# Differential attention: softmax factors by VectorE, one transposition a block

**Profiler page.** One profiled execution on the slowest core, in us unless ns is written; L12 is line 12 of the kernel. 1 busy time (PEld: TensorE's weight loads), 2 busy tenths in 40 slices (PEclk: granted clock), 3 DMA queues, 4 the chain that ended last, 5 costly groups with the idle time before them and its releaser, 6 DMA issues.

```text
span 1747.2 us, 26421 instructions
## 1 busy us (share of the span) xinstructions
PE 1582.5 (91%) x10854; PEld 1317.7 (75%) x10854; DVE 1076.8 (62%) x1634; ACT 705.0 (40%) x1058; POOL 58.8 (3%) x52
## 2 busy tenths in 40 slices
PE   5998989889889999999989989999999888778892
PEld 4887767667677888888867877878799666778882
DVE  5741544545548955755768998364775445667765
ACT  5323323332334333333345223224444345347773
POOL 0000000000000000000000000000000000222221
PEclk9999889898899999999989999999999999689996
DMA  6220000000141222222322222223244202569885
GB/s 236 97 97 1 2 2 2 2 2 26 56 162 49 97 96 97 97 96 97 106 87 73 96 95 79 92 97 132 73 138 152 72 25 104 197 209 358 316 313 214
DMA packets 37829, 189.71 MB, mean 109 GB/s; under 512 B 4304, under 2 KB 4432, under 8 KB 24400
## 3 DMA queue, kind: packets, MB, share of 16 engines
q1 hardware_dynamic: 30672, 167.08, 27.2%
q0 software_dynamic: 4864, 16.78, 2.6%
q10 hardware_dynamic: 2176, 4.19, 0.7%
HBM read 175.46 MB, written 12.58 MB: 108 GB/s over the span
## 4 chain that ended last, share of the span: by engine, by line
PE 76%; DVE 12%; DMA 5%; ACT 4%; issue 2%; POOL 0%; SPq 0%; DVEq 0%; POOLq 0%; ACTq 0%
PE acc L473 19%; PE acc L474 18%; PE acc L475 18%; DMA raw<-wstream 4%; PE acc L733 3%; PE mb L733 2%; PE mb L612 2%; DVE CA L2419 2%; PE mb L602 2%; DVE wl L1953 1%; PE mb L548 1%; PE acc L1038 1%; PE acc L1103 1%; ACT wh L1240 1%; PE mb L604 1%
## 5 line engine op out<-in xcount | busy, mean ns | idle before, releaser
L473 PE MATMUL acc<-XH,wh 128*128 128x512 f32 x1008 | 397.4, 394 | 5.8 <-DVE wl L1953 4.9
L474 PE MATMUL acc<-XL,wh 128*128 128x512 f32 x1008 | 392.9, 390 | 0.0
L475 PE MATMUL acc<-XH,wl 128*128 128x512 f32 x1008 | 392.9, 390 | 0.0
L1253 ACT ACTIVATE wh<-raw 128x2048 fp32r<-128x2048 f32 x99 | 189.4, 1915 | 245.1 <-DMA raw<-wstream 245.1
L1953 DVE TENSOR_TENSOR wl<-raw,wh 128x2048 fp32r<-128x2048 f32 x99 | 226.0, 2287 | 71.6 <-ACT wh L1253 68.8
L473 PEld LDWEIGHTS acc<-XH,wh 128*128 128x128 f32 x1008 | 189.6, 188 | 48.1 <-DVE wl L1953 5.8
L474 PEld LDWEIGHTS acc<-XL,wh 128*128 128x128 f32 x1008 | 189.7, 188 | 41.0 <-issue 2.2
L475 PEld LDWEIGHTS acc<-XH,wl 128*128 128x128 f32 x1008 | 189.7, 188 | 40.0
L1274 ACT ACTIVATE ev<-acc 128x512 f32<-128x512 f32 x146 | 85.7, 598 | 219.5 <-PE acc L475 198.8
L1941 DVE TENSOR_TENSOR wl<-raw,wh 128x1024 fp32r<-128x1024 f32 x96 | 117.3, 1225 | 50.0 <-ACT wh L1240 48.9
L1240 ACT ACTIVATE wh<-raw 128x1024 fp32r<-128x1024 f32 x96 | 101.2, 1058 | 38.9 <-DMA raw<-wstream 37.7
(11 more groups left out here) (525 smaller groups left out, 2819.9 us busy)
## 6 DMA issues: line engine op xcount, KB each, us to landing
raw<-wstream SPq DMA_DIRECT2D x99, 1024.0 KB, 4.8
raw<-wstream SPq DMA_DIRECT2D x96, 512.0 KB, 5.9
YG<-YT ACTq DMA_DIRECT2D x8, 512.0 KB, 5.7
XT<-xT SPq DMA_DIRECT2D x2, 1024.0 KB, 9.6
XT<-xT SPq DMA_DIRECT2D x1, 2048.0 KB, 8.1
XD<-HN SPq DMA_DIRECT2D x4, 512.0 KB, 2.6
out<-XTK SPq DMA_DIRECT2D x4, 512.0 KB, 2.6
cst<-consts SPq DMA_DIRECT2D x1, 1230.0 KB, 18.0
```

The lines of the kernel that those rows point to most:

```text
L473: mm(out_, a[0], b[0], start=start, stop=False)
L474: mm(out_, a[0], b[1], start=False, stop=False)
L475: return mm(out_, a[1], b[0], start=False, stop=stop)
L1253: actv(wh[:, n % RING].rearrange("p a b c -> p (a b c)"), raw[:, n % RING, :], ACT.Copy).then_inc(hi_done, 1)
```

**Old kernel.**

- median of 3 runs: 1742.19 us (1737.66 to 1744.65)
- the profiled execution: 1748.97 us, span 1747.2 us
- PE busy: 1582.5 us (91%)
- DVE busy: 1076.8 us (62%)
- ACT busy: 705.0 us (40%)
- chain of waits, whole span: PE 76%, DVE 12%, DMA 5%, ACT 4%, issue 2%
- chain of waits, 190 to 480 us: L612 9.5% (diagonal products), L733 25.1% (recurrence), L602 8.6% (scores)

**Computes.**

```python
def block(args):                                   # 128 queries
    s = jnp.einsum('bhcqd,bhckd->bhcqk', qblk, kh) * scale
    s = s - slopes[None, :, None, None, None] * dist
    s = jnp.where(dist >= 0, s, NEG_INF)
    pr = jax.nn.softmax(s, axis=-1)
    attn = pr[:, :, 0] - lam * pr[:, :, 1]
    return jnp.einsum('bhqk,bhkv->bhqv', attn, vh)
...
mix = jnp.concatenate([RWKV7(...), rms_norm(o, diff_subln[l])...], axis=-1)
h = h + rms_norm(mix @ w_out[l], ln_attn_post[l])
```

**Change tried.** The diagonal matrices and their tile are gone. VectorE scales the exponentials of the first branch in place, row by row, and adds the second branch times its factor, over the whole width of the unit; TensorE then turns each 128x128 piece of the sum by one transposition.

```diff
-        inv = at("inv", [2, 2, P], ar + 56 * KB + 512)
...
                 pe.wait_ge(s["at_p"], u + 1 + (u % TT == 0))
                 for j in range(u % TT + 1):
-                    for c in range(2):
-                        last = mm(turned_of(u)[:, j * P:(j + 1) * P], SC[:, u % 2, c, j * P:(j + 1) * P],
-                                  inv[:, u % 2, c, :], start=(c == 0), stop=(c == 1))
+                    last = nc.tensor.transpose(turned_of(u)[:, j * P:(j + 1) * P], SC[:, u % 2, 0, j * P:(j + 1) * P], ident)
                 last.then_inc(s["at_t"], 1)
...
             def att_weights(u):
-                x = 2 * (u % 2)
+                w, x = (u % TT + 1) * P, 2 * (u % 2)
+                a, b = SC[:, u % 2, 0, 0:w], SC[:, u % 2, 1, 0:w]
                 dve.wait_ge(s["at_e"], u + 1)
                 link(v.reciprocal(rden[:, x:x + 2], den[:, x:x + 2]))
                 link(v.tensor_scalar(rden[:, x + 1:x + 2], rden[:, x + 1:x + 2], lam_n, None, ALU.mult))
-                for c in range(2):
-                    last = v.tensor_scalar(inv[:, u % 2, c, :], ident, rden[:, x + c:x + c + 1], None, ALU.mult)
-                last.then_inc(s["at_p"], 1)
+                link(v.tensor_scalar(a, a, rden[:, x:x + 1], None, ALU.mult))
+                v.scalar_tensor_tensor(out=a, in0=b, scalar=rden[:, x + 1:x + 2], in1=a, op0=ALU.mult,
+                                       op1=ALU.add).then_inc(s["at_p"], 1)
```

**Outcome.** Run time stayed within half a per cent, down by 0.45%.

The changed kernel took 1735.72 us (median of 12 runs, 1727.50 to 1739.38), the kernel before 1742.68 us beside it (12 runs). The ratio is 0.9955 with a 95% interval of 0.9938 to 0.9973: 0.45% faster, which is 7.8 us of 1742.19, between 4.7 and 10.8. The forecast of 1731 us had 11 us; the range of 1723 to 1740 us holds the measured time, but the 0.62 given to "faster by over 0.5%" went to a class that the median does not reach and that the interval (0.27 to 0.62%) leaves open.

What follows compares the result with a forecast made beforehand. The chain of waits was taken to run almost wholly through in-order TensorE; per head 4.8 - 0.8 - 0.5 - 0.7 = 2.8 us, for four heads 11 us, giving 1731 us, between 1723 and 1740.

Steps and rivals of the forecast that it cites:

- faster by over 0.5%: Outcome class for the whole kernel, given 0.62; within 0.5% had 0.34 and slower 0.04.
- Products against transpositions in the first three blocks: In each head, twelve product records of 1.53 us become three transpositions of about 0.45 us, freeing 1.1 us twice.
- Half of 1.1 us: In each head's first two turns, products also covered the recurrence's waits for its own evictions, so half of 1.1 us returns.
- The fourth block's turn: In each head, 16 product records of 3.78 us become four transpositions of about 1.2 us, freeing 2.6 us.
- VectorE's longer steps on the chain: In each fourth block, a wider scaling and scaled sum, with one more dependent step, add about 0.8 us to the chain.
- The half clock behind the fourth block: After the fourth block's shorter turn, some next products run at the slow rate for longer, about 0.7 us per head.

**Why the prediction was right in direction, and its gain too high by about 3 us.**

The main cause of the measured outcome: of 16 us that the shorter turns freed net of VectorE's longer steps, the half that lies in each head's fourth block was lost again, because TensorE leaves the wait ahead of that block at half clock, and with less work in the turn it did the following products at half clock instead. With the change in the fourth block alone the kernel took 1743.75 us, ratio 1.0008 (0.9992 to 1.0023) to the kernel before; with the change in the first three blocks alone it took 1732.23 us, ratio 0.9946 (0.9931 to 0.9960). The whole change has 0.9955 (0.9938 to 0.9973).

- Products against transpositions in the first three blocks: forecast 1.1 us freed twice in each head. This held: three transpositions took 0.55 us (forecast 0.45) where the twelve records of the products had taken 1.53, and the two traces draw apart by about 1.1 us at each such turn.
- Half of 1.1 us was to come back there, as the products were thought to cover waits of the recurrence. This did not happen; nearly all of it stayed, so this term was too pessimistic by about 0.5 us a head.
- The fourth block's turn: forecast 2.6 us freed. It fell from 3.78 to 1.12 us, 2.66 us.
- VectorE's longer steps on the chain: forecast 0.8 us. TensorE's wait there went from 3.21 to 4.00 us, 0.79 us.
- The half clock behind the fourth block: forecast 0.7 us given back in each head. This is the step that failed in size. The traces give 1.6 to 2.6 us up to the recurrence's readout, 8.5 us in four heads instead of 2.8. The products of values took 18.5 us instead of 12.4 and the readout 6.1 instead of 4.1, with the clock at 0.50 for nearly 8 us from the turn on instead of 5 in the first head. The forecast had the mechanism, but treated the give-back as a part of what was freed; it is about all of it.

The sum by the rows of the traces is 4.4 + 4.2 + 7.5 - 8.5 = 7.6 us, beside 7.8 us (4.7 to 10.8) measured; the forecast's was 11 us. That the two agree so closely is partly luck: with all that the two traces gain and lose elsewhere in the attention stage, 5.8 us stay there. The forecast's two errors worked against each other: 8.6 us stayed in the first three blocks where it had 6.8, and 1.0 us was lost in the fourth where it had 4.4 us gained. For that net error of about 3 us the median stays short of the class held likeliest, over 0.5% faster.

That the clock is the cause was shown from both sides. When the fourth block was given useless work in its turn (each transposition three times, or products with the identity twice, 1.7 and 2.7 us more in a head), the kernel was no slower, 1734.32 and 1734.03 us: the products behind ran faster by what the turn took longer. When four useless products filled 3.7 us of TensorE's wait ahead of the turn (4.0 us long in three heads, 5.8 us in the fourth), the granted clock stayed at 1.00, the products of values fell from 2.08 to 1.12 us, and the kernel took 1718.68 us, ratio 0.9879 (0.9863 to 0.9896). Two such products, over 2.1 us before the turn (3.85 us in the fourth head), were not enough: the clock fell during the turn or right behind it and the products of values stayed at 2.07 us, with 1733.14 us for the kernel. The Trainium skill, in TensorE: Matmul & The Clock Gate, Part 1: The HAM clock gate (the "warmup" mystery), has it that "the default state is throttled, and activity releases the throttle." The traces agree: 0.50 behind the quiet stretch, 1.00 behind work or where the quiet was filled.

What stays open: what sets the exact moments of the rise and the fall. Behind the same 16 product records the first product of values took 1.95, 1.13 and 1.41 us in three heads. Behind two useless products the clock fell after 2.1 us of quiet, and behind four it held through 2.1 us of quiet in the fourth head.

**What to carry to other kernels.**

Where TensorE comes out of a quiet stretch at half clock, read the rows behind the step that you shorten as well as the step: work removed there may be paid for by the next products, so count a gain only where the clock is at full on both sides. Shortening the same turns in the first three blocks, in the midst of dense work, kept nearly all that was freed (8.6 us in four heads, with the granted clock at 1.00 around these turns). Filling most of the quiet stretch itself, 3.7 us of it, was worth more (about 13 us) than the change (7.8 us); a filler of 2.0 us was worth nothing that these runs can tell (1733.14 us, beside 1735.72 us without it).

**What the runs showed of the hardware that was not expected.**

- The fall of the clock can come after the quiet that precedes it: with two useless products ahead of the turn it read 1.00 through 2.1 us of quiet and then fell while TensorE had begun to work again (0.67 over the next 1.0 us, then 0.50 for 5.9 us). With four such products it held through 2.1 us of quiet and the work behind it.
- Useless work can be free within what these runs can tell (about 0.2% to either side): 16 product records of 3.80 us in place of four transpositions of 1.12 us, four times, moved the ratio from 0.9955 to 0.9953.
- Transpositions ran faster at the full clock (four took 0.66 us at 1.00 and 1.12 us at 0.50) and brought the clock back as products did: behind twelve of them (2.82 us) the next product took 1.60 us, behind four (1.12 us) 2.08 us.
